# Row sums of the norms' squares: one fp32 product with ones, or two rounded products of a split sum

## The diff under test

The sum is first split: ScalarE rounds it to fp32r into `ss_hi` (in the place of the squares' buffer), VectorE subtracts and writes the rest to `ss_lo` (in the place of the sum). TensorE then makes two rounded products with a rounded matrix of ones, adding into the same bank. The two new operations stand in the engines' queues at the places that the diff shows.

```diff
+        SUM_AT, SQ_AT = take(TILE), take(TILE)
+        ssum, ss_lo = place("ssum", SUM_AT, [P, S]), place("ss_lo", SUM_AT, [P, S], F32R)
+        sq, ss_hi = place("sq", SQ_AT, [P, S]), place("ss_hi", SQ_AT, [P, S], F32R)
+        ones_r = place("ones_r", take(4 * P), [P, P], F32R)[:, :]
...
+            def sum_hi(name):
+                act.wait_ge(ss_ready, 11 * N0[name] + 9)
+                act.activation(ss_hi[:, :], ssum[:, :], ACT.Copy).then_inc(ss_ready, 1)
...
+            def sum_lo(name):
+                dve.wait_ge(ss_ready, 11 * N0[name] + 10)
+                dve.tensor_tensor(ss_lo[:, :], ssum[:, :], ss_hi[:, :].bitcast(F32), ALU.subtract).then_inc(ss_ready, 1)
...
             mem_chunks("mem_k", ...)          # ScalarE; VectorE has sum_lo at the same place
+            sum_hi("mix_out")
             mem_chunks("mem_v", ...)
...
             residual("mem_o")                 # the same for down1, a_out, down2, down3, c_out
+            sum_hi("mem_o")                   # VectorE: sum_lo
             stat(NS0["mem_o"])                # VectorE: norm_rstd
...
             residual("down0")
+            act.wait_ge(both_ss, KT + 2)
+            act.activation(both_hi[:, :], both_sum, ACT.Copy).then_inc(both_ss, 1)
...
+            dve.wait_ge(both_ss, KT + 3)
+            dve.tensor_tensor(both_lo[:, :], both_sum, both_hi[:, :].bitcast(F32), ALU.subtract).then_inc(both_ss, 1)
...
+                    if i == 1 and (kind, it) == ("up", 0):
+                        sum_hi("down0")       # VectorE: sum_lo, behind the evacuation of "up"
...
             def stat(n):
-                pe.wait_ge(ss_ready, 9 * n)
-                pe.matmul(ps[:, 4, :], ones, ssum[:, :], start=True, stop=True).then_inc(stat_done, 1)
+                pe.wait_ge(ss_ready, 11 * n)
+                pe.matmul(ps[:, 4, :], ones_r, ss_hi[:, :], start=True, stop=False)
+                pe.matmul(ps[:, 4, :], ones_r, ss_lo[:, :], start=False, stop=True).then_inc(stat_done, 1)
...
             def both():
-                pe.wait_ge(both_ss, KT + 2)
-                pe.matmul(ps[:, 5, :], ones, both_sum, start=True, stop=True).then_inc(stat_done, 1)
+                pe.wait_ge(both_ss, KT + 4)
+                pe.matmul(ps[:, 5, :], ones_r, both_hi[:, :], start=True, stop=False)
+                pe.matmul(ps[:, 5, :], ones_r, both_lo[:, :], start=False, stop=True).then_inc(stat_done, 1)
```

More of the change, by code:

```diff
@@ L173, in build @@
         rstd = place("rstd", take(TILE), [P, S])
-        ssum = place("ssum", take(TILE), [P, S])
-        sq = place("sq", take(TILE), [P, S])
+        SUM_AT, SQ_AT = take(TILE), take(TILE)
+        ssum, ss_lo = place("ssum", SUM_AT, [P, S]), place("ss_lo", SUM_AT, [P, S], F32R)
+        sq, ss_hi = place("sq", SQ_AT, [P, S]), place("ss_hi", SQ_AT, [P, S], F32R)
         par = place("par", take(4 * NPAR), [P, NPAR])
@@ L239, in build @@
         both_sum = up_b[:, 0, :]
+        both_hi = place("both_hi", ROPE, [P, S], F32R)
+        both_lo = place("both_lo", TMP + 2 * 4 * (S + 8), [P, S], F32R)
         r_col = small[:, 48:52]
@@ L749, in _ @@
             act.activation(band_r[:, 384:640], band[:, 0:256], ACT.Copy)
+            act.activation(ones_r, ones, ACT.Copy)
             act.activation(eye_r, ident, ACT.Copy).then_inc(const_ready, 1)
@@ L885, in _ @@
             residual("down1")
+            sum_hi("down1")
             act.wait_ge(chunk_done, C0["a_in"])
@@ L998, in _ @@
             residual("a_out")
+            sum_hi("a_out")
             stat(NS0["a_out"])
@@ L1002, in _ @@
             residual("down2")
+            sum_hi("down2")
             stat(NS0["down2"])
@@ L1006, in _ @@
             residual("down3")
+            sum_hi("down3")
             stat(NS0["down3"])
@@ L1021, in _ @@
             residual("c_out")
+            sum_hi("c_out")
             stat(NS0["c_out"])
@@ L1197, in ffn @@
                             dve.tensor_tensor(f_lo[:, k + e, :], up_b[:, e, :], f_hi[:, k + e, :].bitcast(F32), ALU.subtract).then_inc(f_ready, 1)
+                    if i == 1 and (kind, it) == ("up", 0):
+                        sum_lo("down0")
                     if kind_at(i, p + 2) == ("up", True):
@@ L1599, in _ @@
             mem_chunks("mem_k", lambda i: rows(km_lo, i * 2, 2), lambda i: rows(km_hi, i * 2, 2))
+            sum_lo("mix_out")
             mem_chunks("mem_v", lambda i: vm_lo[:, :, bass.ds(i * PAIR, PAIR)], lambda i: vm_hi[:, :, bass.ds(i * PAIR, PAIR)])
@@ L1656, in _ @@
             residual("mem_o")
+            sum_lo("mem_o")
             dve.memset(gate_b[:, :, 0:1], 0.0)
@@ L1667, in _ @@
             residual("down1")
+            sum_lo("down1")
             norm_rstd(NS0["down1"])
@@ L1831, in _ @@
             residual("a_out")
+            sum_lo("a_out")
             norm_rstd(NS0["a_out"])
@@ L1834, in _ @@
             residual("down2")
+            sum_lo("down2")
             norm_rstd(NS0["down2"])
@@ L1837, in _ @@
             residual("down3")
+            sum_lo("down3")
             norm_rstd(NS0["down3"])
@@ L1871, in _ @@
             residual("c_out")
+            sum_lo("c_out")
             norm_rstd(NS0["c_out"])
@@ L1881, in sums @@
                 i = N0[name]
-                base = 9 * i
+                base = 11 * i
                 pool.wait_ge(rstd_ready, i + 1 if i < N0["down1"] else i + 2)
```

## The program it belongs to

```python
def rms_norm(x, g):
    xf = x.astype(jnp.float32)
    y = xf * lax.rsqrt(jnp.mean(xf * xf, axis=-1, keepdims=True) + NORM_EPS) * g.astype(jnp.float32)
    return y.astype(x.dtype)
...
        h = h + token_mixers(rms_norm(h, norm_mix[l]), ...)
        n = rms_norm(h, norm_mem[l])
        h = h + memory_cross_attention(n, mem_n, ...)
        n = rms_norm(h, norm_ffn[l])
        h = h + conv_ffn(n, w_up[l], conv_w[l], conv_b[l], w_down[l])
    return rms_norm(h, final_norm)
...
        x = x + 0.5 * swiglu(rms_norm_2(x, ffn1_norm[layer]), ...)
        hn = rms_norm_2(x, mix_norm[layer])
        x = x + mixer(hn, ...)            # layer 0: pool_mla_mixer, layer 1: gated_conv_mixer
        x = x + 0.5 * swiglu(rms_norm_2(x, ffn2_norm[layer]), ...)
```

## Where the time went without the edit

| what | value |
|---|---|
| median of 3 runs | 2720.7 us (2720.49 to 2720.86) |
| profiled execution | 2721.14 us, span 2719.3 us |
| TensorE busy | 2701.3 us, 99% of the span; granted clock 9 tenths or more in every slice |
| VectorE, ScalarE, GpSimd busy | 76%, 39%, 18% |
| share of the chain that ended last | TensorE 94%, VectorE 3%, GpSimd, ScalarE and issue 1% each |
| `stat` on TensorE (L2081), 8 times | two records each, 591 ns a record |
| VectorE subtraction of 128 x 512 after a ScalarE copy (L1594) | 0.69 us |
| ScalarE rounded copy of 128 x 512 (L577) | 0.71 us |
| last addition into the sum to `stat`, `c_out` | 2377.60 us to about 2379.7 us |

### One profiled run, no edit

One profiled execution on the slowest core, in us unless ns is written; L12 is line 12 of the kernel. 1 busy time (PEld: TensorE's weight loads), 2 busy tenths in 40 slices (PEclk: granted clock), 3 DMA queues, 4 the chain that ended last, 5 costly groups with the idle time before them and its releaser, 6 DMA issues.

```text
span 2719.3 us, 38909 instructions
## 1 busy us (share of the span) xinstructions
PE 2701.3 (99%) x15824; PEld 2381.9 (88%) x15824; DVE 2054.4 (76%) x2044; ACT 1052.6 (39%) x1147; POOL 493.8 (18%) x298
## 2 busy tenths in 40 slices
PE   9999999999999999999999999999999999999999
PEld 7978789888999889998768899988999988889998
DVE  5778766457899789886576888868888665688884
ACT  4333534444344463333363433335333322243332
POOL 0124014031000241002222200023000142510000
PEclk9999999999999999999999999999999999999999
DMA  4221133312323323223301232233232323222332
GB/s 169 80 76 63 48 111 124 107 68 90 108 95 107 112 90 109 102 101 110 114 33 63 93 109 96 107 109 109 94 108 94 111 105 104 98 93 94 109 109 93
DMA packets 39761, 266.22 MB, mean 98 GB/s; under 512 B 4528, under 2 KB 5808, under 8 KB 8240
## 3 DMA queue, kind: packets, MB, share of 16 engines
q1 hardware_dynamic: 38016, 259.02, 27.1%
q10 hardware_dynamic: 1584, 4.87, 0.5%
HBM read 261.77 MB, written 2.10 MB: 97 GB/s over the span
## 4 chain that ended last, share of the span: by engine, by line
PE 94%; DVE 3%; POOL 1%; ACT 1%; issue 1%; DMA 0%; SPq 0%; DVEq 0%; POOLq 0%; ACTq 0%
PE ps L2041 29%; PE ps L2042 29%; PE ps L2043 29%; PE ps L2274 1%; PE ps L2340 1%; PE ps L2371 1%; DVE w_lo L1041 1%; PE ps L2662 1%; PE ps L2634 1%; PE ps L2296 1%; POOL up_b L1902 0%; PE ps L2354 0%; ACT w_hi L527 0%; PE ps L2646 0%; POOL ssum L1896 0%
## 5 line engine op out<-in xcount | busy, mean ns | idle before, releaser
L2041 PE MATMUL ps<-x_hi,w_hi 128*128 128x512 f32 (+1 forms) x1736 | 615.4, 354 | 2.2 <-DVE w_lo L1225 1.5
L527 ACT ACTIVATE w_hi<-stage 128x2048 fp32r<-128x2048 f32 (+1 forms) x241 | 416.2, 1727 | 519.0 <-PE ps L2043 516.6
L2043 PE MATMUL ps<-x_hi,w_lo 128*128 128x512 f32 (+1 forms) x1736 | 605.3, 349 | 0.0
L2042 PE MATMUL ps<-x_lo,w_hi 128*128 128x512 f32 (+1 forms) x1736 | 605.2, 349 | 0.0
L1041 DVE TENSOR_TENSOR w_lo<-stage,w_hi 128x2048 fp32r<-128x2048 f32 (+1 forms) x241 | 505.2, 2096 | 56.4 <-ACT w_hi L527 56.4
L2041 PEld LDWEIGHTS ps<-x_hi,w_hi 128*128 128x128 f32 x1736 | 328.8, 189 | 47.5 <-issue 3.6
L2042 PEld LDWEIGHTS ps<-x_lo,w_hi 128*128 128x128 f32 x1736 | 328.9, 189 | 43.5 <-issue 3.6
L2043 PEld LDWEIGHTS ps<-x_hi,w_lo 128*128 128x128 f32 x1736 | 328.7, 189 | 42.6
L1930 POOL TENSOR_TENSOR up_b<-up_b,gate_b 128x1024 f32<-128x1024 f32 x50 | 119.9, 2397 | 1302.1 <-PE ps L2043 1145.3
L2041 PE MATMUL ps<-f_hi,w_hi 128*128 128x512 f32 x880 | 342.8, 390 | 0.0
L2042 PE MATMUL ps<-f_lo,w_hi 128*128 128x512 f32 x880 | 342.8, 390 | 0.0
(11 more groups left out here) (442 smaller groups left out, 4976.9 us busy)
## 6 DMA issues: line engine op xcount, KB each, us to landing
stage<-in_stream SPq DMA_DIRECT2D x242, 1024.0 KB, 4.8
h<-in_x ACTq DMA_DIRECT2D x2, 1024.0 KB, 5.4
out_x<-h SPq DMA_DIRECT2D x8, 256.0 KB, 2.1
h<-in_x SPq DMA_DIRECT2D x6, 256.0 KB, 3.7
mem_raw<-in_mem ACTq DMA_DIRECT2D x1, 1024.0 KB, 4.9
stage<-in_stream SPq DMA_DIRECT2D x6, 128.0 KB, 4.1
h<-in_x SPq DMA_DIRECT2D x1, 512.0 KB, 6.1
mask_f<-in_constants ACTq DMA_DIRECT2D x1, 448.0 KB, 6.2
```

Source lines behind the costliest of these rows:

```text
L527: act.activation(w_hi[slot][:, 0:width], stage[slot][:, 0:width], ACT.Copy).then_inc(hi_ready, 1)
L2041: pe.matmul(out_ap, wh, xh, start=first, stop=False)
L2042: pe.matmul(out_ap, wh, xl, start=False, stop=False)
L2043: return pe.matmul(out_ap, wl, xh, start=False, stop=last)
```

## A guess before measuring

TensorE, busy for 99% of the span, was taken to bound the kernel. Terms -3.6 + 1.5 + 6.4 = +4.3 us gave 2725.0 us, a slow restart about 2 us more, 2727.0; predicted 2726.7 us, 2723.0 to 2729.0.

## Measured

The edit hardly moved the run time (+0.25%).

The kernel with the change takes 2727.77 us (median of 11 runs, 2726.86 to 2728.10); before it took 2720.79 us (11 runs beside them). The ratio is 1.0025, with an interval from 1.0017 to 1.0033: 7.0 us slower. The profiled execution took 2728.08 us with a span of 2726.2 us, 6.9 us longer than before.

The account below looks back on a forecast made before the run.

Parts of the forecast that it names:

- two rounded products in place of a plain one save 0.40 us, nine times: At all nine sums: a plain fp32 sum takes 0.86 us of TensorE, two rounded products 0.46 us; 3.6 us given back.
- six sums have 2 us of slack for the copy and the subtraction: In six phases, about 2 us before TensorE asks for the sum; copy (0.71 us) and subtraction (0.69 us) fit in.
- the pause at the `mix_out` sum costs 6.4 us and nothing behind it takes it up: At the last `mem_k` chunk, TensorE idles 6.4 us for the subtraction behind VectorE's work; nothing behind has slack to absorb it.
- the strongest other outcome: Pause at `mem_k` short, later slack takes up VectorE's weight work, end near 2719 us; chances 0.40 within 0.2%, 0.03 faster.
- after the pause TensorE restarts slowly, about 2 us: Behind the `mem_k` pause, products may run slowly as at the kernel's start, adding about 2 us; held likelier than not.
- `both` costs 1.5 us more: At `both`, which already waits for GpSimd's last addition, the copy and the subtraction come on top: about 1.5 us.

## Looking back

### Why the prediction was right

The kernel is slower, as forecast. It came out at 2727.77 us against 2720.79 us before, 7.0 us more, where 2726.7 us was predicted (2723.0 to 2729.0).

**The main cause.** The sum of the norm after the mixers (`mix_out`) needs a VectorE subtraction that stands in VectorE's queue behind the work on the last `mem_k` chunk. TensorE has the sum in its own queue directly behind that chunk, so it stops until ScalarE has rounded 2048 columns and copied the result, and VectorE has subtracted twice and handled the weights. TensorE started the sum at 470.94 us in place of 464.57 us and then ran at half its clock for 4.4 us, which cost 2.1 us; with the 0.39 us that the shorter sum saves taken off, 8.06 us in all. With TensorE's sum alone moved behind the next four chunks, and all the new work kept, the kernel took 2719.30 us, which is not to be told from the time before (ratio 0.9995, 0.9986 to 1.0004). With that sum alone made in one plain product again, it took 2720.14 us.

**The step "two rounded products in place of a plain one save 0.40 us, nine times".** Right: the seven sums at which nothing waited saved 0.37 to 0.39 us each. The Trainium skill, in "FP8 and Floating Point Precision", section TensorE Precision Notes, says that a true fp32 product takes four passes through the array. The traces agree roughly: 0.86 us is 3.7 times the 0.23 us step of a rounded product of the same size; the passes themselves show in no row.

**The step "six sums have 2 us of slack for the copy and the subtraction".** Right: TensorE waited at none of them. The copy took 0.63 us, the subtraction 0.69 us; at the sum after the last mixer (`c_out`) the addition ended at 2384.89 us, the subtraction at 2386.28 us, and TensorE began at 2386.99 us.

**The step "the pause at the `mix_out` sum costs 6.4 us and nothing behind it takes it up".** Right to 0.1 us in length, and the later stretches gave nothing of it back: TensorE was 8.05 us late at the next sum, 151 us further on. This was the point where the strongest other outcome (that later slack would take it up, and the kernel would end near 2719 us) went wrong.

**The step "after the pause TensorE restarts slowly, about 2 us".** Right in its mechanism: the granted clock was 0.50 from 471 to 475 us and 1.00 behind that, 2.1 us of loss. With 27 unused products in the pause, the sum came as late, the clock stayed at 1.00, and the kernel took 2725.84 us, 1.9 us less than with the pause idle. The Trainium skill, in "TensorE: Matmul & The Clock Gate", Part 1, gives the array 1.2 GHz after idling and 2.4 GHz once it has been busy. The clock of this trace shows these two levels, 0.50 and 1.00. The size was taken from the kernel's first products, and the trace before bears that out: the twelve records step 0.43 us until 5.41 us and 0.22 us behind, and its first entry of the clock, of the full level, is at 5.42 us (a stretch ahead of the first entry is printed as 1.00). That the size agrees to 0.1 us is luck, though: behind a pause of the same length another trace had 5.5 us of half clock, a loss of about 2.6 us.

**The step "`both` costs 1.5 us more".** Right at the place: the wait grew from 0.15 to 1.69 us. As a term of the whole it is smaller. With that sum alone made in one plain product again the wait went back to 0.15 us, but the kernel took 2728.05 us, no less than with it split. Of the 1.15 us that it should have saved (1.54 us of wait less the 0.39 us that the split saves), 0.66 us went into a longer wait for VectorE's weights 45 us later, since two VectorE operations in between, beside GpSimd's addition, took 4.60 us in place of 3.93 us. The slow stretch behind the main pause differed by half a microsecond between the two traces, ahead of the place that this run changed; why the median gained nothing is open.

**What the sum left out.** The other `down0` sum (two chunks behind `both`) has a new subtraction too, and no term for it. It falls into a stretch of 36 us in which VectorE has no gap, and TensorE's next wait for weights there grew from 0.65 to 0.98 us, which takes back most of what this sum saved. No run takes this subtraction out alone. With it the differences between the starts of the same products in the two traces add up: +8.06 at `mix_out`, +1.15 at `both`, +0.33 here and 7 x 0.38 saved make 6.9 us, the difference of the spans. The forecast's terms made +6.3 us; this 0.33 us and savings of 0.38 in place of 0.40 us are most of what it lacked.

### What to carry to other kernels

When an operand gets one more producer, ask what stands ahead of the new operation in that engine's queue, not how long it takes: 0.69 us of subtraction cost 6.4 us here, since it stood behind work that only starts when the consumer's last product is done. Here the cure was to move the consumer: ScalarE took the sum up only 26 us after TensorE had begun it, and with TensorE's two products behind the next four chunks the kernel was 8.5 us faster, more than the 7.0 us that the change had lost. Moving the subtraction forward in VectorE's queue was not tried; the sum was complete at 450.16 us, ScalarE was idle for 3.4 us up to 453.10 us, and VectorE for 2.9 us up to 455.75 us. Nine savings of 0.38 us are worth 3.4 us together, so one pause of TensorE of this length, with its half clock behind it, is more than they can pay.

### What was not expected of the hardware

The half clock behind a pause is easy to miss: with 4.4 us of work at 0.50 the mean is 0.998 and every slice of the page at 9 tenths, and only the stretch of 4 us itself shows it. What it cost was not the same for the same pause of 6.23 us: 4.4 us of the work behind it ran at half clock in one trace, 5.5 us in another, in which the clock had fallen later in the pause (469.0 in place of 468.5 us, with the sum at 470.35 in place of 470.94 us).

VectorE's operations change their time without a change of their own: the same pair of them (a subtraction of 128 x 2048 and the next operation, of 128 x 1024) took 4.60 us in the kernel with the sum for `both` plain, beside a GpSimd addition of 3.35 us, and 3.93 us where they started 1.3 us later, as that addition of 1.30 us was ending.
